# Other PSUM banks for the decay exponents, and a later gate and norm in the last SSD chunks

## The edit

The exponents of r = 0 now go to banks 4 and 5 and those of r = 1 to banks 2 and 3. In every own step VectorE makes `su_high(g, 1)` ahead of `y_steps`, and ScalarE copies the state behind the first Exp instead of ahead of it. In the steps g >= 28 (`drained`) VectorE gates y behind the state and the mask and norms it behind the scores, and ScalarE makes y's squares, rstd and copy behind both Exps.

```diff
+    def drained(g):
+
+        return g >= 28
+
...
         def exponents(g, r):
...
-            first = 2 + 2 * r
+            first = 4 - 2 * r
...
         def e_exp(g, r):
...
-            act.activation(out=E[g % 2][:, r * 8:r * 8 + 8, :]..., in_=PS[:, 2 + 2 * r:4 + 2 * r, :]..., func=AF.Exp)
+            act.activation(out=E[g % 2][:, r * 8:r * 8 + 8, :]..., in_=PS[:, 4 - 2 * r:6 - 2 * r, :]..., func=AF.Exp)
...
# ScalarE, step g
-            if own(g - 1):
+            if own(g - 1) and not drained(g):
                 y_squares(g - 1)
             if 4 <= t < 8:
                 z_silu(t, st, 1)
-            if own(g - 1):
+            if own(g - 1) and not drained(g):
                 y_rstd(g - 1)
-            if own(g - 2):
+            if own(g - 2) and not drained(g):
                 y_copy(g - 2)
-            if own(g):
-                state_copy(g)
             for c in GLU_MID.get(g, ()):
                 act_tanh(act, 0, c)
...
             if own(g):
                 e_exp(g, 0)
+                state_copy(g)
...
             if own(g):
                 e_exp(g, 1)
+            if own(g - 1) and drained(g):
+                y_squares(g - 1)
+                y_rstd(g - 1)
+            if own(g - 2) and drained(g):
+                y_copy(g - 2)
             for c in GLU_AT.get(g, ()):
                 act_tanh(act, 0, c)
...
# VectorE: the third product of y_steps becomes y_gate
+        def y_gate(g):
+            mt, st = g // 4, g % 4
             dve.wait_ge(*s_y1.at(g, 1))
             dve.wait_ge(*s_sz.at(mt, st, 1))
             dve.tensor_tensor(out=y1, in0=y1, in1=sz[mt % 2][:, st, :], op=ALU.mult).then_inc(*s_y1.inc(g, 2))
...
# VectorE, step g
+            if own(g):
+                su_high(g, 1)
             if own(g - 1):
                 y_steps(g - 1)
+            if own(g - 1) and not drained(g):
+                y_gate(g - 1)
             if core(g - 1) and g - 1 < 31:
                 state_decay(g - 1)
-            if own(g):
-                su_high(g, 1)
             if core(g - 1) and g - 1 < 31:
                 state_add(g - 1)
             if own(g):
                 cb_mask(g)
+            if own(g - 1) and drained(g):
+                y_gate(g - 1)
...
             if own(g + 1):
                 su_high(g + 1, 0)
-            if own(g - 1):
+            if own(g - 1) and not drained(g):
                 y_norm(g - 1)
             if own(g):
                 scores(g)
+            if own(g - 1) and drained(g):
+                y_norm(g - 1)
```

More of the change, by code:

```diff
@@ L1059, in e_exp @@
                 act.wait_ge(*s_ymm.at(g - 2))
-            act.activation(out=E[g % 2][:, r * 8:r * 8 + 8, :].rearrange("p a b -> p (a b)"), in_=PS[:, 2 + 2 * r:4 + 2 * r, :].rearrange("p a b -> p (a b)"), func=AF.Exp).then_inc(*s_Ee.inc(g, r))
+            act.activation(out=E[g % 2][:, r * 8:r * 8 + 8, :].rearrange("p a b -> p (a b)"), in_=PS[:, 4 - 2 * r:6 - 2 * r, :].rearrange("p a b -> p (a b)"), func=AF.Exp).then_inc(*s_Ee.inc(g, r))
         def state_copy(g):
```

## The program it belongs to

```python
def ssd_chunked(xh, dt, A, Bg, Cg):
    ...
    dA = dtc * A.astype(f32).reshape(G, R)
    Acs = jnp.cumsum(dA, axis=2)
    seg = Acs[:, :, :, None] - Acs[:, :, None]
    decay = jnp.exp(jnp.where(causal, seg, -jnp.inf))
    CB = jnp.einsum("bclgn,bcsgn->bclsg", Cc, Bc)
    scores = CB[..., None] * decay * dtc[:, :, None]
    y_diag = jnp.einsum("bclsgr,bcsgrp->bclgrp", scores, x)
    ...
    states = jnp.einsum("bclgn,bclgr,bclgrp->bcgrpn", Bc, decay_to_end * dtc, x)
    def step(carry, inp):
        st, dec = inp
        new = carry * dec[..., None, None] + st
        return new, carry
    ...
    y_off = jnp.einsum("bclgn,bcgrpn,bclgr->bclgrp", Cc, prev, jnp.exp(Acs))
    return (y_diag + y_off).reshape(Bsz, S, H, P)
...
        y = y + ssd_D[i].astype(jnp.float32)[:, None] * xh.astype(jnp.float32)
        y = y.reshape(Bsz, S, SSD_WIDTH) * jax.nn.silu(z.astype(jnp.float32))
        y = rmsnorm(y.reshape(Bsz, S, SSD_GROUPS, SSD_WIDTH // SSD_GROUPS), ...)
```

## The kernel as it stood

| | before |
|---|---|
| median of 3 runs | 1588.2 us (1586.91 to 1627.58) |
| the profiled execution's own time | 1586.37 us |
| span in its profile, slowest core | 1584.7 us |
| spans of the 8 cores | 1569.9 to 1584.7 us |
| TensorE matmul busy | 1395.0 us, 88% |
| VectorE busy | 865.6 us, 55% |
| ScalarE busy | 597.0 us, 38% |
| step 29, 30, 31 of the loop begin at | 503.1, 527.2, 545.5 us |

### One profiled run, no edit

The page is one execution under the profiler, slowest core; times in us unless marked ns, Lnnn a source line. Parts: engine busy times, 40 slices in busy tenths (PEclk is TensorE's granted clock), DMA queues, the critical chain, the costliest instruction groups (busy, mean ns, idle before and its releaser), DMA issues.

```text
span 1584.7 us, 23825 instructions; the slowest of 8 cores (1569.9 to 1584.7 us)
## 1 busy us (share of the span) xinstructions
PE 1395.0 (88%) x8242; PEld 662.2 (42%) x8390; DVE 865.6 (55%) x1216; ACT 597.0 (38%) x951; POOL 246.4 (16%) x170
## 2 busy tenths in 40 slices
PE   4798899888885669999998899989999999999974
PEld 1343444444553444444444344434444444444431
DVE  5255646887878845858583325543444444434446
ACT  2455555666665444242424344443111111111233
POOL 1343436262335300000000000000000000000000
PEclk9899999999998889999999999999999999999986
DMA  8811212020102959222159291004040403030014
GB/s 144 199 54 40 81 54 81 34 68 14 41 15 75 180 137 191 73 88 74 60 103 251 47 197 28 1 1 80 0 80 1 78 3 46 15 45 17 1 54 160
DMA packets 85684, 115.28 MB, mean 73 GB/s; under 512 B 8768, under 2 KB 55872, under 8 KB 83776
## 3 DMA queue, kind: packets, MB, share of 16 engines
q0 software_dynamic: 47856, 41.45, 18.0%
q1 hardware_dynamic: 36272, 71.37, 13.9%
q10 hardware_dynamic: 1440, 0.92, 0.2%
HBM read 129.49 MB, written 25.69 MB: 98 GB/s over the span
## 4 chain that ended last, share of the span: by engine, by line
PE 64%; DVE 12%; issue 9%; ACT 8%; DMA 4%; POOL 1%; DVEq 0%; ACTq 0%; SPq 0%; POOLq 0%
PE PS L71 64%; DVE sb_RA L89 3%; ACT L77 2%; DVE sb_R L86 2%; DVE sb_RX L80 2%; DMA sb_RA<-xT_prev 2%; DMA sb_R<-w_in 1%; DMA xr_s<-sb_xp 1%; ACT sb_RK L77 1%; DVE sb_Sst L80 1%; DVE sb_RA L86 1%; ACT sb_RB L77 1%; DVE sb_t L80 1%; ACT sb_R L77 1%; PE PS L74 1%
## 5 line engine op out<-in xcount | busy, mean ns | idle before, releaser
L71 PE MATMUL PS<-sb_R 128*128 128x512 bf16 (+2 forms) x2041 | 433.3, 359 | 32.0 <-ACT sb_RA L77 8.9
L71 PEld LDWEIGHTS PS<-sb_R 128*128 128x128 bf16 x2096 | 185.6, 99 | 251.4 <-issue 66.0
L77 ACT ACTIVATE sb_sg<-PS 128x512 bf16<-128x512 f32 x88 | 52.5, 597 | 367.5 <-PE PS L71 364.4
L80 DVE TENSOR_TENSOR sb_aT<-PS,sb_sg 128x512 bf16<-128x512 f32 x88 | 60.8, 692 | 237.4 <-PE PS L71 231.2
L71 PE MATMUL PS<-sb_aT,sb_R 128*128 128x512 bf16 x692 | 163.1, 390 | 15.0 <-DVE sb_R L80 7.1
L71 PE MATMUL PS<-sb_RA 128*128 128x512 bf16 x576 | 144.8, 385 | 21.7 <-ACT sb_xbcT L77 7.8
L71 PE MATMUL PS<-sb_R,sb_Wob 128*128 128x512 bf16 x504 | 116.3, 382 | 5.0 <-ACT sb_R L77 3.6
L71 PEld LDWEIGHTS PS<-sb_aT,sb_R 128*128 128x128 bf16 x704 | 70.1, 100 | 102.4 <-issue 28.6
L71 PE MATMUL PS<-sb_R,sb_RA 128*128 128x512 bf16 x472 | 106.1, 379 | 1.4 <-DVE sb_R L86 0.9
L77 ACT ACT_TABLE_LOAD x69 | 88.5, 1283 | 26.8 <-PE PS L71 13.3
L80 POOL TENSOR_TENSOR sb_xw<-sb_xdt,sb_ex 128x1024 bf16<-128x1024 bf16 x31 | 66.3, 2138 | 191.3 <-DVE sb_xdt L80 191.3
(11 more groups left out here) (155 smaller groups left out, 1815.4 us busy)
## 6 DMA issues: line engine op xcount, KB each, us to landing
sb_RA<-xT_own SPq DMA_DIRECT2D x10, 1024.0 KB, 7.0
sb_RA<-xT_prev SPq DMA_DIRECT2D x8, 1024.0 KB, 8.0
sb_xp<-xT_own SPq DMA_DIRECT2D x24, 256.0 KB, 3.1
xr_s<-sb_xp SPq DMA_DIRECT2D x24, 256.0 KB, 3.2
hT_s<-sb_R SPq DMA_DIRECT2D x5, 1024.0 KB, 9.1
sb_R<-w_in POOLq DMA_DIRECT2D x9, 512.0 KB, 23.2
yT_s<-sb_ynT SPq DMA_DIRECT2D x16, 256.0 KB, 2.1
sb_R<-hT_s SPq DMA_DIRECT2D x4, 1024.0 KB, 9.2
```

What stands on the lines that cost most here:

```text
L71: return Quiet() if self.e is None else self.e.matmul(out=out, lhsT=lhsT, rhs=rhs, start=start, stop=stop)
L77: return Quiet() if self.e is None else self.e.activation(**kw)
L80: return Quiet() if self.e is None else self.e.tensor_tensor(**kw)
```

## On the chip

The kernel now needs 0.50% less time.

| | before | after |
|---|---|---|
| median | 1588.2 us | 1579.56 us (1579.29 to 1579.88) |
| ratio to the kernel before | | 0.9950, 95% interval 0.9935 to 0.9964 |
| span in the profile, slowest core | 1584.7 us | 1578.0 us |
| TensorE waits for the state ahead of exponents (slowest core) | 34.2 us | 8.0 us |
| TensorE waits for the load of h in step 29 | none | 9.6 us |

The change made the kernel 0.5% faster, 7.9 us by the ratio (0.0050 x 1588.2); the two medians are 8.6 us apart. That is half of the 16 us forecast, and the interval (5.7 to 10.3 us) leaves the 16 out.

What follows compares the result with a forecast made beforehand. The prediction took a chain through TensorE, VectorE and ScalarE as the bound. About 9 us from four tail steps, 3 from the last and 4 from steps up to 27 made 16 us: 1572 us, range 1561 to 1586.

Steps and rivals of the forecast that it cites:

- The stages behind it only move forward.: The stages after the changed stretch were to start earlier only, with no loss set against the 16 us sum.
- The exponents no longer wait for the state as they did: TensorE's 34.2 us of waits for the state ahead of exponents: first exponents no longer wait for it, only second ones do.
- About 4 us in the steps up to 27: Steps up to g = 27: 9.6 us of waits go, other waits take part back as TensorE is nearly full; about 4 us.
- 2 to 2.5 us in each of the steps 28 to 31, some 9 us: Four tail steps: a step of 18.5 us, Exp pair to Exp pair, becomes some 16.5 us; about 9 us in all.
- 3 us in the last step: Last step: the tanh TensorE awaited 6.0 us goes ahead of y's squares, the next meets the same delay; about 3 us gain.
- The way to the slower side: Tail steps: VectorE's stand before the norm and late tanh delay the next y by 2 to 3 us each; 1596 us.

## Looking back

### Why the prediction was wrong

The prediction was 1572 us, a gain of 16 us; measured was a gain of 7.9 us. The main cause: the gain of the tail was given back to the load of one input. TensorE stood 9.6 us in step 29 for the normed input h of the next stage. With nothing changed but that SyncE issues this load ahead of the store of y(26), the changed kernel took 1568.87 us, 15.7 us under the kernel before by the ratio to its own runs of that kernel (0.9901); the same move in the kernel before changed nothing (ratio 0.9995).

The prediction's steps, one by one:

- "The stages behind it only move forward." This is the step that failed. It took the next stage's data to be there whenever the compute arrives. The trace of before had no wait for it, but only because TensorE came at 523.3 us and h had been issued at 502.7. After the change TensorE was ready at 511.3 us (520.8 - 9.6), while h was issued at 503.2, because its issue stands behind a store, the store behind ScalarE's copy of y(26), and the change puts this copy behind two Exps. With that copy alone put back ahead of the Exps the kernel took 1569.5 us.
- The same change let GpSimd issue 8 loads of w_in over 10 us earlier, ahead of h, and h took 16.7 us to land instead of 9.2. With w_in held until the small loads ahead of h had landed, h took 8.8 us. The prediction had no term for a load that goes forward and slows one that does not.
- The exponents no longer wait for the state as they did: right. These waits fell from 34.2 to 8.0 us, and the first exponents wait for none of it.
- About 4 us in the steps up to 27, as 9.6 us of waits for the state go and other waits take part of it back: near in size by luck, wrong in its reason. From y_off(16) to y_off(27), the chunks' products with the state on TensorE, 217.4 us became 211.7, 5.7 us. The waits for the state went (9.7 us), but other waits took back nearly all of it: TensorE's waits were 27.0 us in all before and 26.7 after. The gain is in its matmuls, which took 5.4 us less (183.5 us instead of 188.9 for as many), at a granted clock of 1.00 instead of 0.97.
- 2 to 2.5 us in each of the steps 28 to 31, some 9 us: as made, the change gained 1.7 us there (75.8 us became 74.0). With the load early it gained 12.2 us, more than forecast and in other parts. Step 28 became 1.5 us longer (16.7 instead of 15.2; TensorE waited 4.1 us for the late copy of y(26)), step 29 9.3 us shorter, step 30 no shorter (its matmuls ran at a granted clock of 0.82, where the kernel before had 0.91) and step 31 4.5 us shorter. The forecast took all four steps to be like one of 18.5 us. Step 29, which took 23.8 us, was misjudged most. In the kernel before, the scores stood there behind a norm of 3.05 us (TensorE waited 2.0 us), and two of VectorE's products ran into GpSimd's and took 2.9 us instead of 1.2.
- 3 us in the last step: it was 0.1 us, and 0.7 us with the load early. The tanh of piece 5 of the gated projection is no longer behind the squares of y(31), but the tanh of the piece before is now behind those of y(30), and the tanh of the piece after behind those of y(31): TensorE waited 1.5 and 4.0 us for them, where it had waited 6.0 once.
- The way to the slower side, VectorE standing before the norm and a late tanh: both are in the trace (VectorE waits 7.2 us for rstd from 480 to 610 us), but with the load early the late gate and norm still gain 8.7 us by the ratios: 1577.91 us without them, 1568.87 us with them.

The wait cost more than itself. TensorE's granted clock was 0.67 of full speed from 503 to 527 us, against 0.93 in the same stretch with the load early, and the gated projection's 15 or 16 matmuls behind the wait took 5.98 us instead of 3.62. 0.67 is a mean of stretches at both levels: 1.00 (2.4 GHz) from 509 to 512 us, 0.50 (1.2 GHz) from 512 to 524 us, where TensorE had stood since 511.3 and the projection began at 520.8, and 1.00 again from 526 us. The Trainium skill (TensorE: Matmul & The Clock Gate, "Part 1: The HAM clock gate") describes a clock that falls to half after idleness and comes back with activity; the rows agree with both levels.

The size of the loss is shown by the experiments, to within the intervals of their ratios. In what proportion the earlier issue of w_in and the unmoved issue of h share it is not: the run that held w_in back put another wait in its place, so the two were not priced apart. An estimate from the rows: issued at 503.2 us and landed in the 9.2 us of the kernel before, h would have been there at 512.4 us, about 1 us behind TensorE. But w_in behind h would then have been the late one: with w_in held back the projection began 38.0 us behind y_off(27), and 36.1 us as the change was made. Only with both out early did it begin at 26.4 us.

### What to carry to other kernels

When a chain is shortened, list what else the engines behind it need at the new, earlier time, and look up when each DMA is issued and what its issue stands behind in program order: a load without a wait today may have 10 us of slack or none. An instruction that is moved back because nothing computes from it may still hold a queue: here a copy of 1 us held a store, the store held the next stage's load, and the load cost half of the gain. Issue loads as soon as their buffers are free, ahead of stores that wait for compute.

### What was not expected of the hardware

- Two loads of 1 MB landed in a median of 9.2 us when they were issued 2 us ahead of 8 loads of w_in (512 KB each in SBUF), in 16.7 us when issued behind them, and in 6.8 us with no load of w_in until they had landed. SyncE's two issue instructions took 2.83 us, 5.64 us and 1.71 us in these three cases.
- VectorE and GpSimd held each other up, VectorE by the same time twice. In step 29 of the kernel before:

```profile
512.76 2.01 POOL L80 TENSOR_TENSOR sb_xw<-sb_xdt,sb_ex 128x1024 bf16<-128x1024 bf16 x1
512.94 2.92 DVE L80 TENSOR_TENSOR sb_Sst<-sb_Sst,sb_ex 128x1024 f32<-128x1024 f32 x1
...
514.74 2.86 POOL L80 TENSOR_TENSOR sb_SUlo<-sb_su_bf,sb_dAl 128x1024 bf16<-128x1024 bf16 x1
515.78 2.91 DVE L80 TENSOR_TENSOR sb_SUhi<-sb_su_bf,sb_dAh 128x1024 bf16<-128x1024 bf16 x1
```

GpSimd's two end at 514.77 and 517.60 us, VectorE's at 515.86 and 518.69: 1.09 us later each time, as if VectorE had begun only when GpSimd was done; alone each takes 1.22 us. GpSimd's second takes 2.86 us, where it takes 1.90 us at 493.25 us, with VectorE's first running into it. The Trainium skill (SBUF — State Buffer, "Who interferes with whom") says that the two share a pair of ports under an exclusive lock, and that the later one waits for the whole of the other's instruction. These rows agree.
